# A decoder trunk step with its projections in plain fp32 instead of three split fp32r matmuls

## The chip, the cores and the metric

The kernel runs on one core of a Trainium2 chip. Its time is device microseconds from one launch to its end, given as the median of several executions. The profile is one further execution, seen by the hardware profiler. TensorE (PE, its weight loads PEld) multiplies, VectorE (DVE), ScalarE (ACT) and GpSimd (POOL) work elementwise, and SyncE (SP) issues the DMAs between HBM and SBUF.

## What is computed

One inference step of a trunk with an even and an odd layer (DEPTH = 2) and D_MODEL = 1024, all in fp32, for 512 prompt tokens and 8 x 8 sample tokens, 576 tokens in all. The projections are the part that the change touches:

```python
def even_mixer(x, ...):            # NSA attention and RG-LRU side by side
    hq, hkv, hg, hx, hgate = split_cols(x @ w_in, (EV_Q, EV_KV, EV_GATE, LRU_WIDTH, LRU_WIDTH))
    ...
    out = jnp.concatenate([o_nsa, y_lru], axis=-1) @ w_out
def odd_mixer(x, ...):             # Mamba-2 SSD and GLA side by side
    z, xbc, dt, gq, gk, gv, gg, ga = split_cols(x @ w_in, ODD_SIZES)
    ...
    out = jnp.concatenate([y, o], axis=-1).astype(x.dtype) @ w_out
def conv_ffn(x, buf, w_up, conv_w, conv_b, w_down):
    u, new_buf = causal_dwconv(x @ w_up, buf, conv_w, conv_b)
    ...                            # gelu(first half) * second half, then @ w_down
```

Each mixer and each FFN is followed by x = layer_norm(ALPHA * x + out). D_FF is 2816.

## The kernel before

All activations lie transposed in SBUF: 128 features on the partitions, the 576 tokens (T) along the free axis, D_MODEL as KD = 8 tiles. A projection makes one tile of 128 output features at a time (index m). It sums over kt tiles k of input features, and the tokens are taken as two halves of HT = 288 columns, one PSUM bank each. Two to four pairs of banks take turns.

To get near fp32 from fp32r operands, every operand is split: high is the value rounded to fp32r, low is the rest. A product of a weight tile with a half of the tokens is then three matmuls into the same bank, high x high, high x low and low x high (L686 to L688 in `SplitWeights.multiply`). The loop is k outside, the half of the tokens (a) inside.

Weights come in chunks of up to 8 tiles of k (512 KB). SP loads chunk i into one of two raw buffers (`load`, L653) once `low_done` says that the buffer was split; ACT writes `w_high` (`split_high`, L660), DVE writes `w_low` (`split_low`, L665), both into 3 slots. TensorE waits for `low_done` at each chunk and signals `used` at its end, which frees the slot and also tells DVE or ACT that the product is out (`product_out`). `ahead(m)` says which chunks ACT and DVE split while tile m is worked on; these calls stand in the instruction order of ACT and DVE between their other work for tile m.

The moving operands are split too. `FinishX` ends the layer norm of the block before: DVE multiplies x by rstd (L730), ACT applies gain and bias, once into `x_high` (L745) and once into x (L746), and DVE forms `x_low` (L708). In the first block x is only split (L704, L708). Before the output projections `cat` is split into `cat_high` and `cat_low` (L704, L708), and the FFN's gated product g into `g_high` (L1305, L1306) and `g_low` (L1353, L1354). The first output tile of a block (m = 0) waits for the low part of each k.

The program is a chain of blocks with a barrier between them: `even_project` (19 output tiles, kt = 8), attention, `mix_and_norm` (8 tiles, kt = 8), `ffn` (44 tiles with kt = 8, then 8 with kt = 22), `odd_project` (36 tiles, kt = 8), GLA and SSD, `mix_and_norm` (8 tiles, kt = 12), `ffn` again, and the store of y. `ProjectAndNorm` is the output projection with the norm's sums: per tile two plain fp32 matmuls with a matrix of ones (L1137) and at the end 16 more over the squares (L1150). In the odd projection `OddDecays` puts small matmuls on TensorE ahead of the tiles 6, 8, 10, 21 and 23. Those at 8, 10, 21 and 23 wait for results that ACT or DVE make after the product of the tile before.

Of the kernel before, what the change touches and what calls it, by code (L numbers as in the profile page):

```python
# [15 lines left out]
F32R = mybir.dt.float32r  # L16
# [103 lines left out]
class Net:  # L120


    def __init__(self, nc, ctx, io):
# [6 lines left out]
        self.xh = self.xl = None  # L130
# [29 lines left out]
    def high(self, k):  # L160
        return self.xh[:, k, :]

    def low(self, k):
        return self.xl[:, k, :]
# [458 lines left out]
class SplitWeights:  # L623

    def __init__(self, net, st, slots, *sources):
# [11 lines left out]
        self.raws = 2  # L640
        self.raw = st.enter_context(net.buf("w_raw", [P, self.raws, size, P]))
        self.high = st.enter_context(net.buf("w_high", [P, slots, size, P], F32R))
        self.low = st.enter_context(net.buf("w_low", [P, slots, size, P], F32R))
        self.landed = [net.sem(f"w_landed{i}") for i in range(self.raws)]
        self.high_done, self.low_done, self.used = net.sem("w_high_done"), net.sem("w_low_done"), net.sem("w_used")

    def load(self, sp, i):

        w_dram, m, k0, n = self.chunks[i]
        r = i % self.raws  # L650
        if i >= self.raws:
            sp.wait_ge(self.low_done, i - self.raws + 1)
        sp.dma_start(self.raw[:, r, 0:n, :], w_dram[m, :, k0:k0 + n, :]).then_inc(self.landed[r], 16)  # L653

    def split_high(self, act, i):
        s, r, n = i % self.slots, i % self.raws, self.chunks[i][3]
        act.wait_ge(self.landed[r], 16 * (i // self.raws + 1))
        if i >= self.slots:
            act.wait_ge(self.used, i - self.slots + 1)
        act.activation(self.high[:, s, 0:n, :], self.raw[:, r, 0:n, :], ACT.Copy).then_inc(self.high_done, 1)  # L660

    def split_low(self, dve, i):
        s, r, n = i % self.slots, i % self.raws, self.chunks[i][3]
        dve.wait_ge(self.high_done, i + 1)
        dve.tensor_tensor(self.low[:, s, 0:n, :], self.raw[:, r, 0:n, :], self.high[:, s, 0:n, :].bitcast(F32), ALU.subtract).then_inc(self.low_done, 1)  # L665

    def ahead(self, m=None):

        lo, hi = (0, self.slots) if m is None else (self.slots + self.tiles[m][0], self.slots + self.tiles[m][1])
        return range(min(lo, len(self.chunks)), min(hi, len(self.chunks)))  # L670

    def multiply(self, pe, m, out_bank, high, low, ready=None):
# [41 lines left out]
class FinishX:  # L714
# [33 lines left out]
    def ready(self, pe, k):  # L748
        self.split.ready(pe, k)
# [1741 lines left out]
```

## Time and profile before

| | |
|---|---|
| median of 3 runs | 2167.81 us (2161.57 to 2179.69) |
| span of the profiled execution | 2151.5 us |
| TensorE busy | 1927.7 us (90%) |
| DVE / ACT / POOL busy | 1031.1 / 669.4 / 240.4 us |
| matmul records, weight loads | 13190 each |
| mean granted clock of TensorE | 0.917 of 2.4 GHz |

The page gives busy time, the span in 40 slices, the chain of work that ended last and the costliest groups of instructions by line. Matmuls are pipelined: the duration of one record is longer than the distance to the next, so the pace is read from counts over a stretch or from starts, not from the mean of a record. A granted clock of 1.00 is 2.4 GHz, 0.50 is 1.2 GHz. An fp32r operand is shown as f32 in the matmul rows.

### The profile page before, as it was taken

What the parts mean: (1) busy time and instruction counts of PE and PEld (TensorE: products, weight loads), DVE (VectorE), ACT (ScalarE), POOL (GpSimd) and SP (SyncE); (2) the same over time, 40 slices, a digit from 0 to 9 for tenths busy, and PEclk for the clock granted to TensorE, in tenths of its full rate; (3) what the DMA queues carried; (4) which work ended last, traced back from release to release, by engine and by line L of the source; (5) the groups of instructions that cost most, each with busy time, mean ns of one, the idle gap of its engine ahead of it and who ended that gap; (6) DMA issues with size and microseconds to landing.
All of it is one profiled execution on the core that took longest, in us unless ns stands there. A gap on an engine that the chain in (4) does not pass through costs nothing. (4 is left out here: it accounts for less than half of the span.)

```text
span 2151.5 us, 31716 instructions
## 1 busy us (share of the span) xinstructions
PE 1927.7 (90%) x13190; PEld 1745.7 (81%) x13190; DVE 1031.1 (48%) x1718; ACT 669.4 (31%) x1288; POOL 240.4 (11%) x388
## 2 busy tenths in 40 slices
PE   6997998896999999996998969788779699999996
PEld 6996666595999999986798958555478699999995
DVE  5563753235666662226463233336652566665223
ACT  2642442224333332115353220111121533333112
POOL 0010000000222220000100010123000122221000
PEclk9996999798999999998999977668789899999998
DMA  4201620011222222213112230100221222222221
GB/s 170 69 32 46 218 83 2 21 60 59 89 79 83 85 77 81 81 35 101 60 60 79 79 121 1 44 1 0 89 81 37 88 79 86 82 80 83 81 76 58
DMA packets 50321, 152.42 MB, mean 71 GB/s; under 512 B 7282, under 2 KB 16946, under 8 KB 49410
## 3 DMA queue, kind: packets, MB, share of 16 engines
q1 hardware_dynamic: 50178, 150.40, 21.6%
q8 instruction: 104, 1.70, 0.3%
q14 instruction: 39, 0.32, 0.0%
HBM read 138.12 MB, written 16.39 MB: 72 GB/s over the span
## 5 line engine op out<-in xcount | busy, mean ns | idle before, releaser
L686 PE MATMUL ps<-x_high,w_high 128*128 128x288 f32 x2288 | 689.8, 301 | 73.9 <-DVE x_low L708 72.6
L687 PE MATMUL ps<-x_low,w_high 128*128 128x288 f32 x2288 | 681.9, 298 | 0.0
L688 PE MATMUL ps<-x_high,w_low 128*128 128x288 f32 x2288 | 679.5, 297 | 0.0
L686 PEld LDWEIGHTS ps<-x_high,w_high 128*128 128x128 f32 x2288 | 435.6, 190 | 81.7 <-issue 51.0
L665 DVE TENSOR_TENSOR w_low<-w_raw,w_high 128x1024 fp32r<-128x1024 f32 (+1 forms) x215 | 253.5, 1182 | 441.0 <-ACT w_high L660 440.9
L688 PEld LDWEIGHTS ps<-x_high,w_low 128*128 128x128 f32 x2288 | 437.6, 191 | 0.0
L687 PEld LDWEIGHTS ps<-x_low,w_high 128*128 128x128 f32 x2288 | 436.6, 191 | 0.3
L660 ACT ACTIVATE w_high<-w_raw 128x1024 fp32r<-128x1024 f32 (+1 forms) x215 | 221.4, 1032 | 529.6 <-PE ps L688 458.9
L686 PE MATMUL ps<-g_high,w_high 128*128 128x288 f32 x704 | 211.1, 300 | 1.7 <-ACT ub L771 1.7
L687 PE MATMUL ps<-g_low,w_high 128*128 128x288 f32 x704 | 207.7, 295 | 0.0
L688 PE MATMUL ps<-g_high,w_low 128*128 128x288 f32 x704 | 206.9, 294 | 0.0
L769 ACT ACTIVATE ub<-ps 128x288 f32<-128x288 f32 x100 | 41.0, 410 | 342.4 <-PE ps L688 342.2
L1338 DVE TENSOR_SCALAR uc<-ub,ffn_par 128x592 f32<-128x592 f32 x88 | 51.9, 590 | 190.3 <-ACT ub L771 190.3
L686 PEld LDWEIGHTS ps<-g_high,w_high 128*128 128x128 f32 x704 | 131.9, 187 | 2.8 <-ACT ub L771 2.2
L687 PEld LDWEIGHTS ps<-g_low,w_high 128*128 128x128 f32 x704 | 132.2, 188 | 0.6
L688 PEld LDWEIGHTS ps<-g_high,w_low 128*128 128x128 f32 x704 | 132.6, 188 | 0.0
L686 PE MATMUL ps<-cat_high,w_high 128*128 128x288 f32 x320 | 99.5, 311 | 22.6 <-DVE cat_low L708 22.6
L1284 POOL COPY ub<-ffn_tails 128x16 f32<-128x16 f32 x88 | 95.5, 1087 | 160.3 <-DVE uc L1340 147.7
L687 PE MATMUL ps<-cat_low,w_high 128*128 128x288 f32 x320 | 96.1, 300 | 0.0
L688 PE MATMUL ps<-cat_high,w_low 128*128 128x288 f32 x320 | 95.6, 299 | 0.0
L686 PEld LDWEIGHTS ps<-cat_high,w_high 128*128 128x128 f32 x320 | 61.7, 193 | 24.8 <-issue 14.5
L1340 DVE SCALAR_TENSOR_TENSOR uc<-ub,ffn_par,uc 128x592 f32<-128x592 f32 x88 | 73.6, 836 | 3.2
(399 smaller groups left out, 2485.6 us busy)
## 6 DMA issues: line engine op xcount, KB each, us to landing
w_raw<-in_w_up SPq DMA_DIRECT2D x88, 512.0 KB, 3.6
w_raw<-in_w_odd SPq DMA_DIRECT2D x36, 512.0 KB, 3.3
w_raw<-in_w_down SPq DMA_DIRECT2D x32, 512.0 KB, 3.6
w_raw<-in_w_even SPq DMA_DIRECT2D x19, 512.0 KB, 3.4
ptok<-in_cache_tok SPq DMA_DIRECT2D x32, 192.0 KB, 2.4
w_raw<-in_w_down SPq DMA_DIRECT2D x16, 384.0 KB, 3.1
w_raw<-in_w_mix SPq DMA_DIRECT2D x16, 384.0 KB, 3.1
w_raw<-in_w_mix SPq DMA_DIRECT2D x8, 512.0 KB, 3.6
```

What stands on the lines that cost most here:

```text
L660: act.activation(self.high[:, s, 0:n, :], self.raw[:, r, 0:n, :], ACT.Copy).then_inc(self.high_done, 1)
L665: dve.tensor_tensor(self.low[:, s, 0:n, :], self.raw[:, r, 0:n, :], self.high[:, s, 0:n, :].bitcast(F32), ALU.subtract).then_inc(self.low_ ...
L686: pe.matmul(out, self.high[:, s, k, :], high(k0 + k)[:, cols], start=first, stop=False)
L687: pe.matmul(out, self.high[:, s, k, :], low(k0 + k)[:, cols], start=False, stop=False)
L688: mm = pe.matmul(out, self.low[:, s, k, :], high(k0 + k)[:, cols], start=False, stop=last)
L769: act.activation(p_tok[:, 0:HT], net.ps[:, b, 0:HT], ACT.Copy)
L1284: pool.tensor_copy(conv_parts(ub[:, m % 2, :], 3)[2], hist[:, m]).then_inc(halo, 1)
L1338: link(dve.tensor_scalar(y[:, 0:N], x[:, 0:N], par[:, m, 0:1], par[:, m, 3:4], ALU.mult, ALU.add))
L1340: dve.scalar_tensor_tensor(y[:, 0:N], x[:, 2:2 + N], par[:, m, 2:3], y[:, 0:N], ALU.mult, ALU.add).then_inc(conved, 1)
```

## The change

The split is gone. `Weights` loads each chunk straight into one of 8 slots (10 in the FFN), each slot with a semaphore of its own, and SP waits for `used` only when it comes round to a slot again. A product is one fp32 matmul. The half of the tokens is now the outer loop: all k of the first half, then all k of the second, the chunk being given back in the second. `FinishX` only scales and shifts x, and TensorE waits for `x_done`; in the even block it waits for no x at all. The output projection of a mixer multiplies `cat` as it lies, the FFN writes g once (two multiplications, prompt and sample tokens apart), and the splits vanish from the instruction order of ACT and DVE. The even block loads three chunks ahead of its small inputs instead of two.

```diff
-class SplitWeights:
+class Weights:
...
-        self.raws = 2
-        self.raw = st.enter_context(net.buf("w_raw", [P, self.raws, size, P]))
-        self.high = st.enter_context(net.buf("w_high", [P, slots, size, P], F32R))
-        self.low = st.enter_context(net.buf("w_low", [P, slots, size, P], F32R))
-        self.landed = [net.sem(f"w_landed{i}") for i in range(self.raws)]
-        self.high_done, self.low_done, self.used = net.sem("w_high_done"), net.sem("w_low_done"), net.sem("w_used")
+        self.w = st.enter_context(net.buf("w", [P, slots, size, P]))
+        self.landed = [net.sem(f"w_landed{i}") for i in range(slots)]
+        self.used = net.sem("w_used")
...
         w_dram, m, k0, n = self.chunks[i]
+        s = i % self.slots
         if i >= self.slots:
+            sp.wait_ge(self.used, i - self.slots + 1)
+        sp.dma_start(self.w[:, s, 0:n, :], w_dram[m, :, k0:k0 + n, :]).then_inc(self.landed[s], 16)
...
-        for i in range(start, end):
-            _, _, k0, n = self.chunks[i]
-            s = i % self.slots
-            pe.wait_ge(self.low_done, i + 1)
-            for k in range(n):
-                if ready is not None:
-                    ready(pe, k0 + k)
-                for a in range(2):
-                    cols = slice(HT * a, HT * a + HT)
-                    out = self.net.ps[:, out_bank + a, 0:HT]
-                    first, last = k0 + k == 0, k0 + k == kt - 1
-                    pe.matmul(out, self.high[:, s, k, :], high(k0 + k)[:, cols], start=first, stop=False)
-                    pe.matmul(out, self.high[:, s, k, :], low(k0 + k)[:, cols], start=False, stop=False)
-                    mm = pe.matmul(out, self.low[:, s, k, :], high(k0 + k)[:, cols], start=False, stop=last)
-            mm.then_inc(self.used, 1)
+        for a in range(2):
+            cols = slice(HT * a, HT * a + HT)
+            for i in range(start, end):
+                _, _, k0, n = self.chunks[i]
+                s = i % self.slots
+                if a == 0:
+                    pe.wait_ge(self.landed[s], 16 * (i // self.slots + 1))
+                for k in range(n):
+                    if a == 0 and ready is not None:
+                        ready(pe, k0 + k)
+                    mm = pe.matmul(self.net.ps[:, out_bank + a, 0:HT], self.w[:, s, k, :], x(k0 + k)[:, cols], start=(k0 + k == 0), stop=(k0 + k == kt - 1))
+                if a == 1:
+                    mm.then_inc(self.used, 1)
...
     def ready(self, pe, k):
-        self.split.ready(pe, k)
+        pe.wait_ge(self.x_done, k + 1)
...
-        wt = SplitWeights(net, st, 3, (io["w_even"], M, KD))
+        wt = Weights(net, st, 8, (io["w_even"], M, KD))
...
-            wt = SplitWeights(net, up, 3, (io["w_up"][layer], 2 * FM, KD), (io[f"w_down{layer}"], KD, FM))
+            wt = Weights(net, up, 10, (io["w_up"][layer], 2 * FM, KD), (io[f"w_down{layer}"], KD, FM))
...
-                        dve.tensor_tensor(u, u, uc[:, (2 * i + 1) % 4, 0:N], ALU.mult).then_inc(made, 1)
...
+                        dve.tensor_tensor(g[:, i, 0:TP], gp, vp, ALU.mult)
+                        dve.tensor_tensor(tok3(g[:, i, :]), gs, vs, ALU.mult).then_inc(made, 1)
```

On TensorE, the start of the even projection read, with what each instruction waits for:

```order
L686 MATMUL ps<-x_high,w_high 128x288 [waits x_low_done_9,w_low_done_6]
L687 MATMUL ps<-x_low,w_high 128x288
L688 MATMUL ps<-x_high,w_low 128x288
L686 MATMUL ps<-x_high,w_high 128x288
L687 MATMUL ps<-x_low,w_high 128x288
L688 MATMUL ps<-x_high,w_low 128x288
L686 MATMUL ps<-x_high,w_high 128x288 [waits x_low_done_9]
```

and in the changed kernel the first four tiles are:

```order
L658 MATMUL ps<-x,w 128x288 [waits w_landed0_3]
L658 MATMUL ps<-x,w 128x288 x15
L658 MATMUL ps<-x,w 128x288 [waits w_landed1_4]
L658 MATMUL ps<-x,w 128x288 x15
L658 MATMUL ps<-x,w 128x288 [waits w_landed2_5,copied_14]
L658 MATMUL ps<-x,w 128x288 x15
L658 MATMUL ps<-x,w 128x288 [waits w_landed3_6,copied_14]
```

48 matmuls per tile have become 16, and the first waits for a landed chunk and no longer for low parts.

On DVE, the start of the first FFN block was:

```order
L665 TENSOR_TENSOR w_low<-w_raw,w_high 128x1024 [waits w_landed0_3]
L730 TENSOR_TENSOR x<-x,rstd 128x576 x3
L708 TENSOR_TENSOR x_low<-x,x_high 128x576 [waits w_low_done_6,x_low_done_9]
L730 TENSOR_TENSOR x<-x,rstd 128x576
L708 TENSOR_TENSOR x_low<-x,x_high 128x576 [waits w_low_done_6,x_low_done_9]
```

and is now (names of semaphores are those that the number was first given, so they do not say what the wait is for):

```order
L678 TENSOR_TENSOR x<-x,rstd 128x576 x8
L1225 TENSOR_SCALAR uc<-ub,ffn_par 128x592 [waits order_16,copied_14]
L1226 SCALAR_TENSOR_TENSOR uc<-ub,ffn_par,uc 128x592 [waits gated_19]
L1227 SCALAR_TENSOR_TENSOR uc<-ub,ffn_par,uc 128x592 [waits gated_19]
L1225 TENSOR_SCALAR uc<-ub,ffn_par 128x592 [waits order_16]
```

The scaling of x stands first, with no split of a weight chunk ahead of it.

On ACT, before the small matmuls of the odd projection's tile 8, the order was:

```order
L660 ACTIVATE w_high<-w_raw 128x1024 [waits x_scaled_10,w_low_done_6]
L1469 ACTIVATE cat_91<-ps 16x576 [waits w_landed1_4]
L1470 ACTIVATE cat_91<-ps 16x576
L769 ACTIVATE ub<-ps 128x288 [waits gated_19]
L770 ACTIVATE ub<-ps 128x224
```

and is now:

```order
L1342 ACTIVATE cat_78<-ps 16x576 [waits w_landed1_4,copied_14]
L1343 ACTIVATE cat_78<-ps 16x576
L708 ACTIVATE ub<-ps 128x288 [waits prep_21,copied_14]
L709 ACTIVATE ub<-ps 128x224
L710 ACTIVATE ub<-ps 128x8x8
```

The two copies for which TensorE waits follow the product of the tile at once.

## Rows read from the trace of the kernel before

**Rows 1.** Page, parts 1 and 2: span, TensorE, and its granted clock.

```profile
span 2151.5 us, 31716 instructions
...
PE 1927.7 (90%) x13190; PEld 1745.7 (81%) x13190; DVE 1031.1 (48%) x1718; ACT 669.4 (31%) x1288; POOL 240.4 (11%) x388
...
PEclk9996999798999999998999977668789899999998
```

**Rows 2.** Table of stretches, up projection: stretch, length, busy (count) per engine, clock.

```profile
540.00:796.00 256.00, 256.00 (x1922) 256.00 (x1921) 163.56 (x218) 94.55 (x221) 70.00 (x120) 1.00 0.28 85
```

**Rows 3.** Groups by line: count | busy us, mean ns | idle before.

```profile
L686 PE MATMUL ps<-x_high,w_high 128*128 128x288 f32 x2288 | 689.8, 301 | 73.9 <-DVE x_low L708 72.6 <-DVE w_low L665 1.1 <-ACT zt L1645 0.2
L686 PE MATMUL ps<-g_high,w_high 128*128 128x288 f32 x704 | 211.1, 300 | 1.7 <-ACT ub L771 1.7
L686 PE MATMUL ps<-cat_high,w_high 128*128 128x288 f32 x320 | 99.5, 311 | 22.6 <-DVE cat_low L708 22.6
...
L1137 PE MATMUL ps<-x,ones_t 128*128 128x288 f32 x128 | 36.2, 409 | 0.0
```

**Rows 4.** Timeline: start, length, engine, line, operation, count.

```profile
1029.99 7.96 PE L619 MATMUL ps<-x,w 128*48 128x288 f32 x32
...
54.17 0.32 PEld L910 LDWEIGHTS ps<-xc,wg 128*128 128x128 f32 x2
54.30 1.02 PE L910 MATMUL ps<-xc,wg 128*128 128x512 f32 x2
```

**Rows 5.** Timeline at the heads of the projection blocks.

```profile
17.27 1.06 ACT L660 ACTIVATE w_high<-w_raw 128x1024 fp32r<-128x1024 f32 x1 [2.32 <-DMA w_raw<-in_w_even]
...
20.41 0.58 PE L686 MATMUL ps<-x_high,w_high 128*128 128x288 f32 x1 [20.41 <-DVE x_low L708]
...
429.52 1.06 ACT L660 ACTIVATE w_high<-w_raw 128x1024 fp32r<-128x1024 f32 x1 [4.10 <-DMA w_raw<-in_w_mix]
...
432.65 0.58 PE L686 MATMUL ps<-cat_high,w_high 128*128 128x288 f32 x1 [8.09 <-DVE cat_low L708]
...
515.03 1.06 ACT L660 ACTIVATE w_high<-w_raw 128x1024 fp32r<-128x1024 f32 x1 [8.68 <-DMA w_raw<-in_w_up]
...
517.26 2.09 DVE L730 TENSOR_TENSOR x<-x,rstd 128x576 f32<-128x576 f32 x3
...
520.61 0.58 PE L686 MATMUL ps<-x_high,w_high 128*128 128x288 f32 x1 [15.78 <-DVE x_low L708]
...
532.58 0.40 PE L686 MATMUL ps<-x_high,w_high 128*128 128x288 f32 x1 [0.36 <-DVE w_low L665]
...
1567.06 0.84 ACT L660 ACTIVATE w_high<-w_raw 128x768 fp32r<-128x768 f32 x1 [7.67 <-DMA w_raw<-in_w_mix]
...
1570.44 0.58 PE L686 MATMUL ps<-cat_high,w_high 128*128 128x288 f32 x1 [12.56 <-DVE cat_low L708]
```

**Rows 6.** Table of stretches, as rows 2; the granted clock is third from last.

```profile
496.40:504.80 8.40, 8.39 (x32) 5.50 (x32) 3.92 (x6) 5.98 (x8) 0.00 (x0) 1.00 0.00 0
520.60:526.30 5.70, 5.69 (x23) 5.58 (x24) 5.33 (x8) 5.70 (x8) 0.00 (x0) 0.50 0.00 0
...
1072.50:1082.50 10.00, 9.85 (x32) 8.24 (x33) 4.51 (x7) 1.33 (x6) 1.14 (x1) 0.50 0.18 59
...
1390.00:1405.20 15.20, 15.17 (x32) 10.47 (x32) 0.00 (x0) 4.56 (x7) 0.90 (x7) 0.50 0.00 0
```

**Rows 7.** Timeline of the odd projection where TensorE waits in mid-stream.

```profile
1051.06 1.06 ACT L660 ACTIVATE w_high<-w_raw 128x1024 fp32r<-128x1024 f32 x1 [4.01 <-PE ps L688]
...
1053.41 2.29 PE L1451 MATMUL ps<-cat 16*128 16x288 f32 x8 [2.47 <-ACT cat L1470]
1072.65 4.17 PE L1451 MATMUL ps<-cat 16*128 16x288 f32 x8 [2.58 <-ACT cat L1475]
...
1154.17 0.82 PE L1456 MATMUL ps<-diag,ones_t 16*128 16x192 f32 x2 [3.65 <-issue]
...
1172.19 0.26 PE L1462 MATMUL ps<-ident_t,cumA 16*128 16x16 f32 x1 [2.96 <-ACT DL L1498]
```

More of the change, by code:

```diff
@@ L15 @@
 I32 = mybir.dt.int32
-F32R = mybir.dt.float32r
 ALU = mybir.AluOpType
@@ L158, in recycle, with x_of @@
         self.live = []
[L160 to L164, printed above, removed]
+    def x_of(self, k):
+        return self.x[:, k, :]
     def bank(self, b, parts=P):
@@ L662, in split_low @@
[L662 to L670, printed above, removed]
@@ L853, in _ @@
             def _(sp):
-                for m in range(2):
+                for m in range(3):
                     wt.load(sp, m)
@@ L941, in _ @@
                             pe.wait_ge(copied, m - 1)
-                        wt.multiply(pe, m, 2 * (m % 2), net.high, net.low, fin.ready if m == 0 else None)
+                        wt.multiply(pe, m, 2 * (m % 2), net.x_of)
                     for g in range(2):
@@ L1142, in on_tensor @@
                 pe.wait_ge(self.z_done, m - 1)
-            self.wt.multiply(pe, self.m0 + m, 2 * (m % 2), self.high, self.low, self.ready if m == 0 else None)
+            self.wt.multiply(pe, self.m0 + m, 2 * (m % 2), self.src, self.ready if m == 0 else None)
             if m:
@@ L1154, in on_scalar @@
         net = self.net
-        for m in range(KD):
-            for i in self.wt.ahead(self.m0 + m):
-                self.wt.split_high(act, i)
         for k in range(KD):
@@ L1187, in mix_and_norm, with ready @@
     with ExitStack() as st:
-        cat_high, cat_low = (st.enter_context(net.buf(n, [P, kt, T], F32R)) for n in ("cat_high", "cat_low"))
-        high, low = lambda k: cat_high[:, k, :], lambda k: cat_low[:, k, :]
-        parts = Split(net, lambda k: cat[:, k, :], high, low)
-        wt = SplitWeights(net, st, 3, (net.io[f"w_mix{layer}"], KD, kt))
+        wt = Weights(net, st, 8, (net.io[f"w_mix{layer}"], KD, kt))
         sq, mean = st.enter_context(net.buf("sq", [P, 2, T])), st.enter_context(net.buf("mean", [P, T]))
-        proj = ProjectAndNorm(net, wt, 0, high, low, parts.ready, "ln_mix", layer, sq, mean[:])
         normed = net.sem("normed")
-        def chunk_ks(i):
-            _, m, k0, n = wt.chunks[i]
-            return range(k0, k0 + n) if m == 0 else ()
+        def ready(pe, k):
+            if norm_w is not None and k < 8:
+                pe.wait_ge(normed, k + 1)
+        proj = ProjectAndNorm(net, wt, 0, lambda k: cat[:, k, :], ready, "ln_mix", layer, sq, mean[:])
         with nc.Block() as block:
@@ L1214, in _ @@
             def _(act):
-                for i in wt.ahead():
-                    wt.split_high(act, i)
-                    for k in chunk_ks(i):
-                        if norm_w is not None and k < 8:
-                            act.wait_ge(normed, k + 1)
-                        parts.split_high(act, k)
                 proj.on_scalar(act)
@@ L1265, in _ @@
                     sp.dma_start(tails[:], io["ffn_hist"][layer]).then_inc(small_landed, 16)
-                    for i in range(wt.raws, len(wt.chunks)):
+                    for i in range(2, len(wt.chunks)):
                         wt.load(sp, i)
@@ L1290, in _ @@
                             pe.wait_ge(copied, m - 3)
-                        wt.multiply(pe, m, 2 * (m % 4), net.high, net.low, fin.ready if m == 0 else None)
+                        wt.multiply(pe, m, 2 * (m % 4), net.x_of, fin.ready if m == 0 else None)
                     pe.wait_ge(copied, 2 * FM)
@@ L1574, in _ @@
                 decays.load(sp)
-                for m in range(wt.raws, M):
+                for m in range(2, M):
                     wt.load(sp, m)
@@ L1599, in _ @@
                     decays.on_tensor(pe, m, w48)
-                    wt.multiply(pe, m, 2 * (m % 2), net.high, net.low, fin.ready if m == 0 else None)
+                    wt.multiply(pe, m, 2 * (m % 2), net.x_of, fin.ready if m == 0 else None)
                     if m > 32:
```

142 lines of the change are left out of this document (22 added, 120 removed).

## Prediction

> **What bounds the kernel now.** I read the page first. TensorE is busy for 1927.7 of 2151.5 us, no other engine for half of the span, and the slices of granted clock show few low ones [rows 1]. So the next question is whether TensorE waits inside the projections or only between them. The table of stretches answers it for the up projection: in 256.00 us it is busy for 256.00 and starts 1922 matmuls, DVE being busy for 163.56 and ACT for 94.55 [rows 2]. Nothing holds TensorE up there. Each product of one weight tile with one half of the tokens is three matmuls (L686, L687, L688), so 1922 / 3 = 640.7 products took 256 us: **0.400 us a product**, 133.3 ns a matmul. The groups of the page count the products: 2288 + 704 + 320 = 3312 [rows 3]; at 0.400 us they are 1325 us, 62% of the span. The rest is attention, SSD, GLA and the norms, which the change leaves alone.
>
> Then the timeline at the heads of the six projection blocks, where TensorE stands still until the first weights and x have been split, and lastly the waits inside the odd projection.
>
> **What one product costs after the change.** It becomes one fp32 matmul of 288 columns. The trace of before has such matmuls: the sums over `ones_t` in L1137 and the narrow projection L619. First, how many records does one leave? The code calls L1137 16 times in each of four norms, 64 times; the group has 128 records [rows 3]. So an fp32 call is two matmuls on the engine, where an fp32r call is one (3312 records for 3312 calls in each of three lines). Second, how far apart are they? 32 records of L619 lie in 7.96 us [rows 4]. The last one's record is about 0.41 long (the mean of L1137's [rows 3]) and 31 steps precede it: (7.96 - 0.41) / 31 = 243.5 ns, the first step being a little longer than the rest; 242.5 is the usual one. The second witness is L1150, 128 weight columns: 32 records in 8.40 us with seven short waits for ACT inside [rows 6], (8.40 - 0.41) / 31 = 258 ns with them. 242.5 ns is 240 ns (2 x 288 columns at 2.4 GHz) and 2.5 more. So **a call costs 0.485 us against 0.400**, three products in one instruction notwithstanding.
>
> Why is fp32r no faster than 133.3 ns, when 288 columns at 2.4 GHz are 120? L910's first matmul starts at 54.30, its weight load at 54.17, when the matmul before it started [rows 4]: a load of 128 columns needs 0.13 us and begins when the previous matmul does. In the fp32r stream this load sets the pace, in the fp32 stream 242.5 ns of streaming hide it. L910 changes its 128 weight columns from call to call and still goes on without a gap.
>
> The Trainium skill, "TensorE: Matmul & The Clock Gate", section "Back-to-back issue gap", puts the isolated step at N/2.4 + 2.5 ns, 122.5 ns for 288 columns, and "FP8 and Floating Point Precision", section "TensorE Precision Notes", gives true fp32 four passes. By these two as an estimate the old product would be 367.5 ns, the new one 485, and the added time 389 us rather than 282. The trace agrees on fp32 (242.5 ns for two passes) and not on the short stream (133.3), and the measured step decides.
>
> First term: 3312 x (0.485 - 0.400) = **+281.5 us**. All of it is on the path, since TensorE has no idle time where these products run. DVE loses its low parts and ACT its high parts, but neither is waited for in the stream, so that is worth nothing there. The outer loop over halves holds each weight chunk until the second half; a tile needs 16 x 0.485 = 7.76 us, and before, one chunk per tile arrived every 6.4 us (16 x 0.400) without a stop, so 8 to 10 slots are not short.
>
> **The heads of the blocks.** In the first FFN, ACT starts to split the first chunk at 515.03 (it has just landed), TensorE starts at 520.61 when x_low is there, and its second tile starts at 532.58 [rows 5]. The first tile thus took 11.97 us where 6.4 would do. Afterwards TensorE needs the raw chunk and x_done alone. The block starts at about 511.6; DVE then scales x at once (three tiles in 2.09 us [rows 5]) and ACT finishes it at about the same pace, so the first x is ready near 513.3, the last near 519, and the chunk at about 515.1 comes last. What remains is the low clock: TensorE was granted 0.50 in its first 5.7 us here [rows 6], and fp32 at 0.50 takes double (L2224 and L2225: 32 records in 15.20 us, 475 ns each [rows 6]). I take 4.4 us of low clock, 2.2 us lost. First tile done: 515.1 + 7.76 + 2.2 = 525.1. Before, at the new rate, it would have been 532.58 + 16 x 0.085 = 533.9. Gain 8.8 us. The odd projection and the second FFN repeat the pattern of these three events within 0.2 us: 27 us for three heads. The even block goes from 20.41 to 17.3 and the first output projection from 432.65 to 429.5, their clock loss unchanged: 3.1 us each. The second output projection goes from 1570.44 to 1567.1 and is no longer paced by cat_low: 3.3 us, and 2.3 of the 4.5 us by which its first tile ran over, 5.6 us [rows 5]. In sum **-39 us**. Here the time goes to what is late next, the landing of the first chunk; nothing in this change makes that earlier, and it is issued ahead of the others as before.
>
> **Waits inside the odd projection.** Four times TensorE waits for ACT or DVE, and there the removed split lies ahead of the result: L660 at 1051.06, then the copies, then L1451 at 1053.41 after 2.47 us idle; the others have 2.58, 3.65 and 2.96 us [rows 7]. Each loses about 0.96 us of ACT's split: -3.8 us. After these waits the clock is down (10.00 us at 0.50 behind the second [rows 6], some 23 us in all, about 12 us lost). Shorter waits may keep part of it; I count 3 us. **-7 us**. In the even projection the tiles with gates and rope run about 3 us over their own matmuls for waits on ACT and DVE, which get 1.36 us more per tile and less work: **-3 us**.
>
> **Sum**, against the profiled execution: 2151.5 + 281.5 - 39 - 7 - 3 = 2384 us. The median of the runs is 2167.8, 16.3 above that span: **2400 us**.
>
> **Bounds.** Low: 240 ns a record (265 us), heads -39, even -4, odd -16 (waits and all of the clock): 2151.5 + 265 - 59 + 16.3 = 2374. High: heads give only their earlier start (-20), nothing else: 2151.5 + 281.5 - 20 + 16.3 = 2429. The runs of before spread by 9 us around their middle, so I widen to 2368 to 2436.
>
> **Rivals.**
> *Faster: the weight load sets the pace of fp32 too.* If the array took both halves of fp32 at one column a cycle, a record would cost what fp32r's does, 133.3 ns, a call 0.267, and the sum would be 2151.5 - 3312 x 0.133 - 49 + 16 = 1678 us. It decides once a call falls under about 0.385 us (49 us of other gains over 3312 calls). For it speaks only that the short stream is bound by the load. Against it stand both witnesses at 242.5 ns. 3%.
> *Much slower: the weight load is laid bare.* With new weights in every record and no slack, a record would cost 242.5 + 107 ns, 707 us more, near 3100 us. L1150's first record after each wait does pay such a step (its block of 32 is 0.5 us over 31 steps and the waits), and both witnesses of long streams are imperfect: L619 loads 48 columns, L1150 always the same ones. Against it: L910's 128 changing columns stay hidden. 4%.
> *The clock falls.* L2224 streamed fp32 for 15.2 us at a granted 0.50 [rows 6]. If the projections did too, a call would cost 0.96 us and the kernel some 1570 us more. But those matmuls use 16 rows of the array; L1150 with 128 rows ran 8.40 us at 1.00 [rows 6]. 3%.
> *The prefetch gets in the way.* Up to ten chunks are now asked for at a block's start; if these delayed small inputs, the heads would gain little: the upper end, 2430. 8%, inside the range.
> That fp32 would replace the triple only in part can't be: the list of instructions shows one matmul per product everywhere.
>
> **Chances.** The forecast's own case 82% and the slow heads 8%; load laid bare 4%, clock 3%, faster 3%. A measurement tells about 1% from no change: faster 3%, within 1% 1%, slower 96%.
>
> **What would show it.** In the profile after: one matmul group in the projections with 6624 records, 242.5 ns apart in the up projection, a tile every 7.76 us; TensorE's first matmul of each block 3 to 6 us earlier and released by the chunk's DMA rather than DVE; the waits before the four matmuls of the odd projection 1 us shorter; DVE and ACT less busy without effect. It is wrong if the step in the stream is not 242.5 ns, if the granted clock there is not 1.00, or if TensorE waits for a landed chunk in mid-stream.

## The result, and the profile after

The changed kernel takes 2396.2 us (median of 4 runs, 2379.12 to 2409.01) against 2164.69 us for the kernel before (4 runs, 2157.31 to 2179.69): a ratio of **1.1055**, 95% interval 1.0982 to 1.1128. The forecast was 2400 us with a range of 2368 to 2436. In all medians here and below, runs more than 1.5% above the fastest of their kernel are left out (one of 2479.76, one of 2182.66, one of 2179.7 and one of 2166.58 us). The ratios are those of the record; the quotient of two medians can differ from them by 0.002.

The page of the kernel after, parts 1, 2 and 5, answers to [rows 1] and [rows 3] (the groups give count | busy us, mean ns of a record | idle before and what ended most of it):

```profile
span 2389.5 us, 24228 instructions
...
PE 2210.4 (93%) x9878; PEld 1674.6 (70%) x9878; DVE 724.2 (30%) x1407; ACT 401.5 (17%) x933; POOL 163.4 (7%) x388
...
PEclk9995798998999999998999988578798999999998
...
L658 PE MATMUL ps<-x,w 128*128 128x288 f32 x4576 | 1128.3, 410 | 48.5 <-DMA w<-in_w_up 20.8
...
L658 PE MATMUL ps<-g,w 128*128 128x288 f32 x1408 | 343.9, 406 | 1.7 <-ACT ub L710 1.7
...
L658 PE MATMUL ps<-cat,w 128*128 128x288 f32 x640 | 161.4, 413 | 14.2 <-DMA w<-in_w_mix 14.2
```

There are 4576 + 1408 + 640 = 6624 records for 3312 products, two for a call as foretold, where before there were 9936. 3312 records less, and TensorE is busy for 282.7 us more. The other two signs are in the same lines: DVE and ACT have 307 and 268 us less to do and the total is longer all the same, and what ends TensorE's idle time before the projections is now the DMA of the weights, not `x_low` or `w_low`.

The table of stretches in the up projection answers to [rows 2] (stretch, length, busy (count) of PE, PEld, DVE, ACT and POOL, granted clock, DMA share, GB/s):

```profile
570.00:826.00 256.00, 256.00 (x1057) 200.58 (x1056) 86.38 (x132) 36.33 (x116) 33.35 (x99) 1.00 0.22 70
```

Again TensorE has no idle time in 256 us, at a granted clock of 1.00. 1057 records are 242.2 ns each (two of them were under way at an edge; by the starts of the records the step is 242.5 ns). A product takes **0.485 us**, as predicted.

To see where the rest went, I took from both traces the starts of the first and of the last projection matmul in each block, and how long the granted clock was at 0.50 in between ("low"):

| stretch, us | before | after | difference |
|---|---|---|---|
| even projection | 144.9 | 168.8 | +23.9 |
| attention, to the next projection | 267.3 (low 73.6) | 276.8 (low 102.2) | +9.5 |
| output projection 0 | 59.0 | 69.6 | +10.6 |
| norm, to the first FFN | 28.9 | 25.1 | -3.8 |
| up and down projection 0 | 434.8 | 521.2 | +86.4 |
| norm, to the odd projection | 30.4 | 25.0 | -5.4 |
| odd projection | 274.1 (low 28.6) | 307.0 (low 14.7) | +32.9 |
| GLA and SSD, to the next projection | 310.5 (low 180.6) | 301.1 (low 166.7) | -9.4 |
| output projection 1 | 87.0 | 100.7 | +13.7 |
| norm, to the second FFN | 30.8 | 25.3 | -5.5 |
| up and down projection 1 | 434.8 | 521.1 | +86.3 |

With 2.8 us less before the first projection matmul and 1.6 us for the end and rounding, this is the difference of the spans, 238.0 us. The projections themselves grew by 253.8 us.

The timeline of the kernel after at the heads of the blocks answers to [rows 5]:

```profile
17.61 2.77 PE L658 MATMUL ps<-x,w 128*128 128x288 f32 x5 [17.61 <-DMA w<-in_w_even]
...
463.22 3.25 PE L658 MATMUL ps<-cat,w 128*128 128x288 f32 x6 [5.28 <-DMA w<-in_w_mix]
...
554.37 5.44 DVE L678 TENSOR_TENSOR x<-x,rstd 128x576 f32<-128x576 f32 x8 [1.47 <-PEq L155]
555.16 6.17 ACT L685 ACTIVATE x<-x,ln_gb 128x576 f32<-128x576 f32 x8 [6.05 <-DVE x L678]
557.90 5.42 PE L658 MATMUL ps<-x,w 128*128 128x288 f32 x12 [10.30 <-DMA w<-in_w_up]
...
1104.15 2.29 PE L658 MATMUL ps<-x,w 128*128 128x288 f32 x4 [10.15 <-DMA w<-in_w_odd]
...
1712.21 2.29 PE L658 MATMUL ps<-cat,w 128*128 128x288 f32 x4 [8.94 <-DMA w<-in_w_mix]
...
1838.25 4.21 PE L658 MATMUL ps<-x,w 128*128 128x288 f32 x8 [10.48 <-DMA w<-in_w_up]
```

All six are released by the landing of the chunk. TensorE's idle time in the brackets is 2.8 us shorter in front of the first output projection (8.09 before), 5.5 at the first FFN (15.78 before; the whole gap shrank by 3.8), 3.6 at the second output projection (12.56). At the FFN, DVE and ACT have finished the first x by about 555.9, two us before the chunk is there: the order of arrival that the prediction worked out.

The waits inside the odd projection, in the timeline of TensorE, answer to [rows 7]:

```profile
1178.21 2.17 PE L1324 MATMUL ps<-cat 16*128 16x288 f32 x8 [1.44 <-ACT cat L1343]
...
1199.30 2.77 PE L1324 MATMUL ps<-cat 16*128 16x288 f32 x8 [1.55 <-ACT cat L1348]
...
1291.57 0.56 PE L1329 MATMUL ps<-diag,ones_t 16*128 16x192 f32 x2 [1.20 <-issue]
...
1308.35 0.20 PE L1335 MATMUL ps<-ident_t,cumA 16*128 16x16 f32 x1 [0.51 <-ACT DL L1371]
```

They were 2.47, 2.58, 3.65 and 2.96 us; together they fell by 6.96 us.

### The profile page after: what moved, and what is told of

Read it like the earlier page. It is cut to its first block and busy times, and to the rows that moved or that the text cites. A ratio compares the mean times of both kernels' runs of the same rounds, so it can differ in the third digit from the quotient of the medians.

```text
span 2389.5 us, 24228 instructions
## 1 busy us (share of the span) xinstructions
PE 2210.4 (93%) x9878; PEld 1674.6 (70%) x9878; DVE 724.2 (30%) x1407; ACT 401.5 (17%) x933; POOL 163.4 (7%) x388
## 3 DMA queue, kind: packets, MB, share of 16 engines
q8 instruction: 78, 1.28, 0.2%
## 5 line engine op out<-in xcount | busy, mean ns | idle before, releaser
L658 PE MATMUL ps<-x,w 128*128 128x288 f32 x4576 | 1128.3, 410 | 48.5 <-DMA w<-in_w_up 20.8
L658 PEld LDWEIGHTS ps<-x,w 128*128 128x128 f32 x4576 | 876.7, 192 | 295.0 <-DMA w<-in_w_up 21.7
L658 PE MATMUL ps<-g,w 128*128 128x288 f32 x1408 | 343.9, 406 | 1.7 <-ACT ub L710 1.7
L658 PEld LDWEIGHTS ps<-g,w 128*128 128x128 f32 x1408 | 267.4, 190 | 76.4 <-ACT ub L710 2.6
L658 PE MATMUL ps<-cat,w 128*128 128x288 f32 x640 | 161.4, 413 | 14.2 <-DMA w<-in_w_mix 14.2
L658 PEld LDWEIGHTS ps<-cat,w 128*128 128x128 f32 x640 | 123.8, 194 | 49.6 <-DMA w<-in_w_mix 14.9
L1227 DVE SCALAR_TENSOR_TENSOR uc<-ub,ffn_par,uc 128x592 f32<-128x592 f32 x88 | 73.5, 835 | 3.2
L1226 DVE SCALAR_TENSOR_TENSOR uc<-ub,ffn_par,uc 128x592 f32<-128x592 f32 x88 | 73.5, 835 | 3.1
L313 PE MATMUL ps<-diag,probs 128*128 128x128 f32 x320 | 59.1, 319 | 1.7 <-DVE diag L375 1.7
L304 PE MATMUL ps<-kT,qT 64*128 64x128 f32 (+3 forms) x128 | 58.0, 548 | 0.9 <-PEq L217 0.9
L356 ACT ACTIVATE probs<-ps,nmx 128x128 f32<-128x128 f32 (+3 forms) x64 | 33.8, 528 | 86.3 <-DVE nmx L382 86.3
L1185 POOL COPY ub<-ffn_tails 128x16 f32<-128x16 f32 x88 | 33.3, 380 | 161.7 <-DVE uc L1227 147.6
```

The lines of the kernel that those rows point to most:

```text
L304: pe.matmul(net.ps[:, S[u % 3], 0:n], qT[64 * h:64 * h + 64, j, P * qt:P * qt + P], kT[64 * h:64 * h + 64, br, 0:n], start=True, stop=True ...
L313: mm = pe.matmul(net.ps[:, TURNED[u % 2], P * k:P * k + P], probs[:, u % 3, P * k:P * k + P], diag[:, u % 3, :], start=True, stop=True)
L356: act.activation(probs[:, i % 3, 0:n], net.ps[:, S[i % 3], 0:n], ACT.Exp, bias=nmx[:, i % 3:i % 3 + 1], accum_out=sums[:, i % 3:i % 3 + 1] ...
L658: mm = pe.matmul(self.net.ps[:, out_bank + a, 0:HT], self.w[:, s, k, :], x(k0 + k)[:, cols], start=(k0 + k == 0), stop=(k0 + k == kt - 1))
L1185: pool.tensor_copy(conv_parts(ub[:, m % 2, :], 3)[2], hist[:, m]).then_inc(halo, 1)
L1226: link(dve.scalar_tensor_tensor(y[:, 0:N], x[:, 1:1 + N], par[:, m, 1:2], y[:, 0:N], ALU.mult, ALU.add))
```

## The experiments

The theory to be tested: the added time is the price of the fp32 call (0.485 against 0.400 us) times 3312, and removing the splits gives back some 50 us at heads and waits. The first rivals: the new order or the deeper prefetch has a share in it. The first four kernels were run together, beside 7 runs of the kernel before (median 2156.68 us).

**The price of the call alone.** The kernel before, with its splits, buffers and order, but one fp32 matmul in place of three; the low parts are made and not used:

```diff
-                    pe.matmul(out, self.high[:, s, k, :], high(k0 + k)[:, cols], start=first, stop=False)
-                    pe.matmul(out, self.high[:, s, k, :], low(k0 + k)[:, cols], start=False, stop=False)
-                    mm = pe.matmul(out, self.low[:, s, k, :], high(k0 + k)[:, cols], start=False, stop=last)
+                    mm = pe.matmul(out, self.high[:, s, k, :].bitcast(F32), high(k0 + k)[:, cols].bitcast(F32), start=first, stop=last)
```

> The kernel before with everything kept (both raw buffers, all splits on ACT and DVE, k outside, all waits), only the three fp32r matmuls of a product replaced by one fp32 matmul of the high parts. The low parts are made and not used, so the result lacks their share. Theory (a product costs 0.485 us on TensorE instead of 0.400, and the removed splits gave back about 45 us at block heads and mid-stream waits): before + 281.5 us, less about 6 us that the slower first tiles hide, so ratio to before 1.125 to 1.13, and some 40 to 45 us above the changed kernel. In the up projection a tile every 7.76 us. Rival (the splits cover nothing of worth, only the first start moves by 3 to 5 us a block): ratio 1.115 or less, under 20 us above the changed kernel.

Measured: 2439.69 us (3 runs), ratio 1.1299 (1.1242 to 1.1357), so 283 us above before, and 43.5 us above the full change, where 40 to 45 were expected. Its table of stretches, and its table of waits: the first matmuls of projections, then the four waits in the odd projection (us, times, longest):

```profile
600.00:856.00 256.00, 256.00 (x1057) 200.56 (x1057) 135.40 (x182) 78.62 (x183) 57.65 (x99) 1.00 0.22 68
...
PE ps L686 <- DVE x_low L706: 70.3, 10, 20.9
...
PE ps L1454 <- issue: 3.6, 1, 3.6
PE ps L1460 <- ACT DL L1496: 3.0, 1, 3.0
...
PE ps L1449 <- ACT cat L1473: 2.6, 1, 2.6
PE ps L1449 <- ACT cat L1468: 2.5, 1, 2.5
```

The pace is that of the kernel after (1057 records in 256 us) though DVE and ACT still split everything: the loss belongs to the instruction and not to order, slots or landing. The heads wait for `x_low` as before. The medians put the worth of the splits' removal at 43.5 us. The profiled executions are 58.5 us apart (2448.0 and 2389.5); 29.9 us more at low clock in attention, GLA and SSD account for 12.6 of it, at the rate of 0.42 found below, and 45.9 are left. Predicted were 39 + 7 + 3 = 49 against the kernel before, of which slower first tiles hide some in this kernel. The two kernels also differ in loop order and slots, which the next two runs take up.

The lines on the odd projection close a rival to the account of its waits: that longer tiles alone give ACT and DVE time enough. With the splits kept, the tiles are as long as after the change, and the four waits are 2.5, 2.6, 3.6 and 3.0 us, as before. In the even projection it is the other way round. There the tiles between the first and the last run over their own matmuls by 21.5 us in all before, by 18.9 with the splits kept and by 18.8 after: the 2.7 us gained come from the longer tiles, not from the removed splits.

**The outer loop.** The kernel after, with k outside and the halves inside:

```diff
-        for a in range(2):
-            cols = slice(HT * a, HT * a + HT)
-            for i in range(start, end):
+        for i in range(start, end):
...
+                for a in range(2):
+                    cols = slice(HT * a, HT * a + HT)
```

> The changed kernel with the loops turned back: k outside, the half of the tokens inside, so that two calls in a row have the same weights. Theory (the streaming of 288 columns twice sets the pace, weight loads are hidden): same time as the changed kernel within 0.3%, ratio to before 1.10 to 1.11, step of 242.5 ns unchanged. Rival (the loop order matters, by the same weights twice or by two banks in turn): another step, each 2.5 ns a record being 17 us.

Measured: 2397.73 us, ratio 1.1132 (1.1082 to 1.1182); the kernel after has 2396.2. The ratio lies above the 1.10 to 1.11 expected, since the runs of before beside it were 8 us quicker than those beside the kernel after (2156.68 and 2164.69); the times of the two changed kernels agree within 0.1%. The stretch reads as after's:

```profile
570.00:826.00 256.00, 256.00 (x1058) 200.56 (x1057) 86.35 (x131) 36.29 (x116) 33.33 (x100) 1.00 0.21 69
```

The order of the loops is worth nothing that can be told.

**The depth of the prefetch.** The kernel after with few slots:

```diff
-        wt = Weights(net, st, 8, (io["w_even"], M, KD))
+        wt = Weights(net, st, 3, (io["w_even"], M, KD))
...
-            wt = Weights(net, up, 10, (io["w_up"][layer], 2 * FM, KD), (io[f"w_down{layer}"], KD, FM))
+            wt = Weights(net, up, 4, (io["w_up"][layer], 2 * FM, KD), (io[f"w_down{layer}"], KD, FM))
```

> The changed kernel with 3 weight slots (4 in the FFN) instead of 8 and 10. Theory (a tile takes 7.76 us, a chunk lands 3.6 us after its issue, so depth is worth nothing and costs nothing): same time as the changed kernel within 0.3%. Rival 1 (the burst of up to ten chunks at a block's head delays small inputs or the first chunk): faster, first matmul of the blocks earlier. Rival 2 (depth is needed): TensorE waits for landed chunks in mid-stream, each wait of 1 us a tile being 150 us.

Measured: 2387.82 us, ratio 1.1056 (1.1004 to 1.1107).

```profile
570.00:826.00 256.00, 256.00 (x1058) 200.56 (x1057) 86.33 (x131) 36.27 (x116) 33.27 (x99) 1.00 0.22 68
```

Neither better nor worse than after within the intervals (the profiled spans are 2394.5 and 2389.5 us), and no wait for a chunk in mid-stream. The ten chunks asked for at once do not hurt either. The 512 KB chunks of `w_mix` did land later with eight slots, 7.3 us after their issue in the median against 3.7 with three, but TensorE did not wait for them: the fourth rival has no share in the result.

**Why 133.3 ns?** The prediction said that a weight load of 128 columns sets the pace of fp32r. To test this the kernel after was given bare streams of 48 matmuls each behind its end, with weights that change from call to call, of several widths:

```diff
+            def stream(count, n, w, dt):
+                for j in range(count):
+                    t = net.x if dt is F32 else xr
+                    pe.matmul(net.ps[0:w, j % 2, 0:n], t[:, j % 8, 128 * (j % 3):128 * (j % 3) + w], t[:, (j + 3) % 8, 0:n], start=True, stop=True)
```

> The changed kernel with a block of bare matmul streams behind its end, 48 matmuls each with new weights every time. Theory (an fp32r matmul waits for its 128-column weight load of about 0.13 us, fp32 of 288 columns hides it): step of fp32r with 128, 256, 288 columns all 133 ns, 320 columns 136, 384 columns 162, 512 columns 216; 288 columns with 64 weight columns 122.5 ns; fp32 with 288 columns 242.5 ns a record, two records a call, with 512 columns 429. Rival (the 13 ns over 120 are a fixed cost of fp32r matmuls, whatever the load): 128 columns 67 ns, 256 columns 120, 320 columns 147, 64 weight columns still 133.

All streams of the table ran at a granted clock of 1.00. The timeline of this kernel shows pieces of the fp32r streams (start, length, then the shape and the count):

```profile
2428.81 1.39 PE L2201 MATMUL ps<-xr 128*128 128x128 f32 x11
...
2439.82 1.61 PE L2201 MATMUL ps<-xr 128*128 128x288 f32 x11
...
2449.70 1.48 PE L2201 MATMUL ps<-xr 128*128 128x320 f32 x9
...
2464.77 1.75 PE L2201 MATMUL ps<-xr 128*128 128x512 f32 x7
```

A piece is its count less one steps and a last record of 0.27 to 0.39 us, so 1.61 us are (1.61 - 0.29) / 10 = 132 ns a step. The medians of the distances between all starts in each stream, per record:

| columns, weight columns | fp32r, ns | columns / 2.4 GHz | fp32, ns | 2 x columns / 2.4 GHz |
|---|---|---|---|---|
| 128, 128 | 112 | 53.3 | 112 | 106.7 |
| 256, 128 | 120 | 106.7 | | |
| 288, 128 | 131 | 120.0 | 242.5 | 240.0 |
| 320, 128 | 147 | 133.3 | | |
| 384, 128 | 173 | 160.0 | | |
| 512, 128 | 227 | 213.3 | 429 | 426.7 |
| 288, 64 | 132 | 120.0 | | |

The theory fell. If the load set the pace, 256 and 288 columns would take the same time and 64 weight columns would make it shorter. Instead fp32r takes its columns and 11 to 14 ns more, from 256 columns up, whatever the load. The rival, a fixed price per fp32r matmul, has these right and misses one: at 128 columns the step is 112 ns, not 67. There something else sets the pace; whether it is the load was not separated. Nor was the step of 133.3 ns in the projections, 2 ns above that of the bare stream. fp32 takes its two passes and 2.5 ns at 288 and 512 columns, and 5 ns at 128. Changing weights at 128 columns keep 242.5 ns, which also closes the rival in which the load is laid bare.

The table shows as well that the result is one for wide products. At 128 columns three fp32r steps are 0.336 us and one fp32 call is 0.224, so there the comparison turns round; no kernel was run with it.

The Trainium skill, "TensorE: Matmul & The Clock Gate", section "Back-to-back issue gap", has N/2.4 + 2.5 ns for one matmul alone. With N counted twice the trace agrees for fp32 (242.5 and 429 ns); for fp32r it does not: 131 and 227 ns are 8 to 11 ns longer.

The last four kernels ask whether the gain of the removed splits can be had without paying for fp32 everywhere. They share 16 runs of the kernel before (median 2161.93 us).

**The order of ACT.** The kernel before; in the odd projection ACT's split of the weights ahead is moved behind the decays and the copies:

```diff
                     wt.product_out(act, m)
-                    for i in wt.ahead(m):
-                        wt.split_high(act, i)
                     if m:
                         decays.on_scalar(act, m - 1)
...
+                    for i in wt.ahead(m):
+                        wt.split_high(act, i)
```

> The kernel before with one change of order on ACT in the odd projection: the high parts of the weights are made behind the copies and the work of the decays in each tile, not ahead of them. Theory (in the changed kernel the four mid-stream waits of TensorE got shorter because that split no longer lies ahead of the results it waits for, and the low clock behind them went too): the odd projection 6 to 12 us shorter than before, ratio 0.994 to 0.997, each of the four waits about 1 us shorter. Rival (the gain there came from the slower tiles, which give ACT and DVE more time): no change, 1.000.

Measured: 2154.55 us (10 runs), ratio 0.9947 (0.9912 to 0.9982); the odd projection went from 274.1 to 266.0 us, and its time at low clock from 28.6 to 19.2 (a second profile of the kernel before has 276.0 and 33.2). The timeline of this kernel: TensorE, then ACT and DVE ahead of its third wait.

```profile
1065.11 2.17 PE L1451 MATMUL ps<-cat 16*128 16x288 f32 x8 [1.44 <-ACT cat L1470]
...
1081.83 3.41 PE L1451 MATMUL ps<-cat 16*128 16x288 f32 x8 [1.55 <-ACT cat L1475]
...
1163.20 0.97 PE L1456 MATMUL ps<-diag,ones_t 16*128 16x192 f32 x2 [5.24 <-issue]
...
1160.54 1.05 ACT L660 ACTIVATE w_high<-w_raw 128x1024 fp32r<-128x1024 f32 x1
...
1161.62 1.23 DVE L665 TENSOR_TENSOR w_low<-w_raw,w_high 128x1024 fp32r<-128x1024 f32 x1 [5.40 <-ACT w_high L660]
1162.76 0.34 DVE L1540 TENSOR_TENSOR diag<-ident_t,al 16x192 f32<-16x192 f32 x1
```

The first two waits are exactly as in the kernel after (1.44 and 1.55 us): what lay ahead of the result there was ACT's split, 1.06 us, and they fell by 1.03. The fourth fell to 0.51 as well. The third became longer, 5.24 us in place of 3.65. The rows say why: `diag` is made by DVE, and ahead of it in DVE's order stands `split_low`, which waits 5.40 us for ACT's split, now late. A split put behind on one engine delays the other's share of it; putting both behind suggests itself, but was not run.

Why, then, did the third and fourth wait fall by 2.45 us in the full change, when ACT's split is 1.06 us long? ACT's timeline ahead of the fourth wait, kernel before and kernel after:

```profile
1169.35 1.06 ACT L660 ACTIVATE w_high<-w_raw 128x1024 fp32r<-128x1024 f32 x1 [4.80 <-PE ps L688]
1170.42 1.28 ACT L1498 ACT_TABLE_LOAD   x1
1171.72 0.33 ACT L1498 ACTIVATE DL<-ps 128x192 f32<-128x192 f32 x1
```

```profile
1300.79 1.28 ACT L1371 ACT_TABLE_LOAD   x1
1307.88 0.33 ACT L1371 ACTIVATE DL<-ps 128x192 f32<-128x192 f32 x1 [5.81 <-PE ps L658]
```

Before, the split waits for the product (4.80 us), and behind the split stands a table load of 1.28 us for the exponential. With the split gone the table load comes next after the work before, so ACT does it at 1300.79, in the time in which it waits anyway. Both leave the path: 1171.72 - 1169.35 = 2.37 us. The third wait has the same two instructions ahead of it (L660 at 1150.64 and the load of L1495 at 1151.71), and the same 2.45 us. The first two results (L1469, L1470) need no new table, and their waits fell by the split alone.

**The first tile in plain fp32.** The kernel before, where tile 0 of each block is multiplied from the raw weights and from x or `cat` as they are, while the splits for tile 1 are made:

```diff
+    def first_tile(self, pe, out_bank, x, ready):
...
+            pe.wait_ge(self.landed[i % self.raws], 16 * (i // self.raws + 1))
...
+                for a in range(2):
+                    mm = pe.matmul(self.net.ps[:, out_bank + a, 0:HT], self.raw[:, i % self.raws, k, :], x(k0 + k)[:, HT * a:HT * a + HT],
+                                   start=(k0 + k == 0), stop=(k0 + k == kt - 1))
```

> The kernel before with only the first output tile of each block in plain fp32, straight from the raw weights and the unsplit x or cat; the splits for the other tiles are made while it runs. Theory (the heads lose their time because the first product waits for splits): TensorE's first matmul 5.5 us earlier in both FFN blocks and the odd projection and 3 us in the other three blocks, the first tile of the FFN about 10 us instead of 12; in all 25 to 32 us less, ratio 0.985 to 0.989. Rival (the splits are then late for the second tile): the second tile waits 3 to 5 us in each block and less than 12 us are left.

Measured: 2144.79 us (8 runs), ratio 0.9935 (0.9894 to 0.9975): 17 us less than before by the medians, where 25 to 32 were expected. Timeline of TensorE and ACT at the first output projection:

```profile
444.73 10.13 PE L687 MATMUL ps<-cat,w_raw 128*128 128x288 f32 x32 [4.99 <-DMA w_raw<-in_w_mix]
...
458.40 1.06 ACT L663 ACTIVATE w_high<-w_raw 128x1024 fp32r<-128x1024 f32 x1 [10.22 <-DMA w_raw<-in_w_mix]
...
462.69 0.99 PE L1162 MATMUL ps<-x,ones_t 128*128 128x288 f32 x3 [1.44 <-DVE x L1200]
```

The head starts as early as in the kernel after, and the gaps between the blocks shrank as expected (28.9 to 23.6, 30.4 to 24.5, 30.8 to 25.2 us). But the raw buffer is now held by the first tile until it is multiplied, so a later chunk lands late: ACT stands idle for 10.22 us until 458.40, DVE's split comes behind it, and the sum over tile 0 waits for DVE (1.44 us). The first output projection takes 62.1 us in place of 59.0, the even one 146.9 in place of 144.9. Of these 3.1 and 2.0 us, 1.4 each are the price of the first tile, 16 x 0.085 us; in the even projection no wait is added. The other blocks do not grow.

**Both.** The two edits together:

> Both edits in one: first tile of each block in plain fp32, and the later high parts on ACT in the odd projection; everything else as before with three fp32r matmuls. Theory: the two gains are at different places and add up, 31 to 44 us, ratio 0.980 to 0.986; this is faster than both kernels, since it takes what the changed kernel gained beside its products without the 0.085 us a product. Rival: as for the single edits.

Measured: **2123.79 us** (3 runs), ratio 0.983 (0.9774 to 0.9886). This version beats both kernels, the one before by 1.1 to 2.3%: it keeps the cheap triple in mid-stream and uses fp32 only where the split is what TensorE waits for. The odd projection takes 264.9 us. By the medians the gains are 7.4, 17.1 and, together, 38.1 us. In the profiled executions, less the low clock in attention, GLA and SSD at 0.42, they are 11.6, 23.2 and 32.8: within what the runs can tell, the two edits add up.

**How much is the clock?** The kernel before once more, profiled again, for the part of the difference that no edit explains:

> The kernel before once more, for a second profile of the stretches that no kernel here changes (attention between the even projection and the first output projection, GLA and SSD between the odd projection and its output projection). The first profile had 73.6 us at the low clock in attention, the changed kernel's 102.2 us and 9.5 us more time there. Theory (the clock in attention differs from execution to execution): another low-clock time than 73.6 us, with about 0.38 us more time for each us of it. Rival (the change makes attention slower): 73.6 us again within 5.

Measured: 2142.32 us, span 2140.6. The tables of stretches over the attention, from the last matmul of the even projection to the first of the output projection: kernel before, then this second profile of it, then the kernel with ACT's order changed, then the kernel after, then the kernel with the bare streams.

```profile
165.30:432.60 267.30, 235.49 (x1726) 164.56 (x1724) 120.79 (x409) 88.81 (x255) 0.00 (x0) 0.86 0.24 74
```

```profile
165.30:429.10 263.80, 231.65 (x1726) 162.72 (x1724) 120.36 (x409) 88.96 (x255) 0.00 (x0) 0.88 0.24 75
```

```profile
165.40:447.50 282.10, 250.59 (x1727) 173.91 (x1725) 120.33 (x409) 89.29 (x255) 0.00 (x0) 0.81 0.22 70
```

```profile
186.40:463.20 276.80, 248.43 (x1725) 172.78 (x1723) 118.81 (x406) 87.20 (x250) 0.00 (x0) 0.82 0.23 72
```

```profile
186.80:478.30 291.50, 263.20 (x1726) 181.23 (x1724) 118.78 (x406) 86.69 (x250) 0.00 (x0) 0.76 0.22 68
```

The first three run the same instructions up to there, and take 267.3, 263.8 and 282.1 us at granted clocks of 0.86, 0.88 and 0.81 (73.6, 64.0 and 109.2 us at low clock). The second profile differs from the first by only 3.5 us; the third row is the better witness. From the first to the third, 35.6 us more at low clock cost 14.8 us, or 0.42 us each. The last two rows run the same instructions too, and there 35.0 us more at low clock (137.2 for 102.2) cost 14.7 us, the same rate. By that rate the 102.2 us at low clock after the change cost 12.0 us more than the 73.6 before, which with the 2.8 us of the earlier head leaves 9.2 of the 9.5 us found. So attention is longer in the profile after because this execution was granted less clock there, not because of the change. All ten profiles bear this out: less TensorE's idle time at the next head and less 0.42 us for each at low clock, they have 227 to 229 us there, splits or not, and 221 to 224 in GLA and SSD. In GLA and SSD it is the reverse: 13.9 us less at low clock (-5.8) and the head (-3.6) make -9.4, the whole of it. I did not find what decides how much low clock an execution gets.

## Why the prediction was right

By its own steps, in the profiled executions (predicted, then found):

| step | predicted | found | how it was found |
|---|---|---|---|
| product, 3312 x 0.085 | +281.5 | +281.5 | step of 242.5 ns, every up and down tile |
| heads, six of them | -39 | -35.7 | -23.9 earlier starts, -11.8 in the first tiles |
| odd projection beyond its head | -7 | -12.7 | 32.9 less 576 x 0.085, less the head's -3.3 |
| even projection beyond its head | -3 | -2.8 | 23.9 less 304 x 0.085, less +0.9 in its first tile |
| clock in attention, GLA and SSD | 0 | +6.2 | 12.0 - 5.8, by 0.42 us for each at low clock |
| sum | +232.5 | +236.5 | measured +238.0 |

**The pace** was right, and rightly read from two witnesses of the kernel before: the count of `ones_t` records gave two records a call, and L619's 32 records gave 243.5 ns, taken as 242.5. It adds 281.5 us, and all the rest takes back some 50, so nothing else could turn the sign.

**The reason given for the old pace was wrong.** "In the fp32r stream this load sets the pace" doesn't hold: with 64 weight columns the step stays 132 ns, and with 320 columns it grows to 147. The number in the sum did not depend on it, since 0.400 us came from the trace, but a forecast for other widths would have: at 512 columns the load theory gave 216 ns for fp32r, the chip takes 227. The row on L910 (a load that begins when the previous matmul does) showed an order of events, not who sets the pace. The 107 ns that the rival of the bare load added stand in no row either, and the streams with changing weights show none of them.

The estimate that the prediction works out from the Trainium skill ("TensorE: Matmul & The Clock Gate", "Back-to-back issue gap", and "FP8 and Floating Point Precision", "TensorE Precision Notes") has a slip: four passes of 122.5 ns are 490 ns and not 485, which makes it 406 us, against 281.5 found.

**Heads.** The mechanism was right, chunk last and low clock behind it, and so was the size, within 10%. The three large ones gave 3.8 to 5.5 us in the start and 3.2 to 3.4 in the first tile, 7.0 to 8.9 each, for 8.8 predicted. The even block's first tile, counted with its clock loss unchanged, runs over by 2.8 us and not 1.9, so the 3.1 us were 1.9: after the change TensorE stood at half pace for its first 5.5 us there (480 ns a record), before for 4.1 us (240 ns). This differs between executions: the kernel with few slots runs over by 1.65 us, the second profile of the kernel before by 1.4.

**Odd projection.** The term was mis-sized, -7 for -12.7 (the second profile of the kernel before would make it about 2 us more). Its first part said 0.96 us for each of four waits, the length of ACT's split; they fell by 1.03, 1.03, 2.45 and 2.45 us. In the last two a table load of 1.28 us stood behind the split and left the path with it. The prediction had looked only at what is removed, and not at what stood pinned behind it. The second part, 3 us for clock coming back, was about 6: time at low clock fell from 28.6 to 14.7 us, and a full TensorE loses half of it. The lower bound (-16 for waits and all of the clock) had held this.

**Even projection.** The -3 was found at -2.8. Of the two reasons given, more time per tile and less work, the first did it: the kernel with the splits kept has the gain as well.

**From span to median.** The 16.3 us between the median and the profiled span were taken over unchanged. They are no fixed part: each run is only 1.8 us longer than its own span (2391.32 and 2389.5 in the profiled one). The rest is that the profile of before was an execution with much clock: 0.917, where later runs of that kernel have 0.918 at 2151 to 2155 us and 0.912 at 2162 to 2166. In the runs after, time goes with the mean granted clock: 2379.12 us at 0.934, 2391.32 at 0.928, 2401.09 at 0.924, 2409.01 at 0.920. After the change the profiled span lies 6.7 us under the median, 9.6 less than before, and its sum was 5.5 us too small (2384 for 2389.5), of which the clock is about 6. These two cancel to 3.8 us of 2400: part of the closeness is luck, and the range, not the third digit, is what the working supports.

**Rivals.** Faster by a load-paced fp32, the load laid bare, and the fallen clock are each closed by one row: 242.5 ns a record at a granted clock of 1.00. The prefetch is closed by the kernel with few slots.

## What to carry to other kernels

For 288 columns, three fp32r matmuls (0.400 us) beat one fp32 call (0.485 us), at 128 columns by the bare streams they would not, and fewer instructions and 575 us less of work on DVE and ACT buy nothing where TensorE is the bound; splitting costs only where TensorE waits for it, at a block's head and where a small result queues behind a split. So mix: fp32 for the first tile, the split triple in mid-stream, and ACT's splits behind the results that TensorE waits for (DVE's too, by the rows, though that was not run); look for table loads pinned behind them. To price a change of instruction, look for the same form elsewhere in the trace and read its pace from the distance of starts; before adding "median minus span", compare a run with its own span.

## What the runs showed of the hardware

- An fp32r matmul takes its columns at 2.4 GHz and 11 to 14 ns more (131 ns for 288 columns, 227 for 512), an fp32 record its two passes and 2.5 ns (242.5 and 429 ns for the same widths). I had expected the weight load behind the first; 64 weight columns changed nothing (132 ns). At 128 columns another limit holds for fp32r, 112 ns, where columns and surcharge would be 64 to 67; an fp32 record takes 112 ns there too, 5 more than its two passes.
- The time that TensorE spends at 1.2 GHz in a sparse stretch varies from one execution to the next for the same instructions: 64.0, 73.6 and 109.2 us in the same attention, which makes it 263.8 to 282.1 us long, and in the kernel after and its copy with streams 102.2 and 137.2 us, 276.8 and 291.5 long. Each such us costs 0.42. In the stream of the up projection, behind its first tiles, the clock is 1.00 in every profile. A comparison of two profiles has to take this out before it looks for an effect of a few us.
